# Feeding the first three weight tiles of a mixer from the unnormed input, and reordering VectorE's convolutions

## The edit

The gates tile moves from place 0 to place 8 of the stream: `xc` chunks 0 to 2 are now tiles 0 to 2, the sigmoid half of b 3 and 4, its other half 5 and 6, the last `xc` chunk 7. Tiles 0 to 2 run on the input times the norm's gain, not yet divided by the root mean square; ScalarE puts each chunk into a PSUM bank and copies its high part out, VectorE subtracts for the low part, and VectorE multiplies the three results by the reciprocal root afterwards. The sum of squares comes in the middle of tile 2. The input arrives in four pieces behind the first weight tile, and GpSimd splits that tile in halves. Tiles 3 to 5 open on the normed input. VectorE's order becomes: the norms, the 31-tap convolution, the 4-tap convolutions, the gate rows. On TensorE the token-major tiles 13 and 14 now come ahead of the wait for `xconv` and `rows`. Three small VectorE products of parameters move to a later stage.

```diff
 
     gates = np.zeros((D, P), np.float32)
     gates[:, 0:4], gates[:, 32:36] = w_in[:, 2048:2052], w_in[:, 2052:2056]
+    for c in [8, 9, 10, 6, 7, 4, 5, 11]:
+        add(w_in, chunk(c))
     add(gates, slice(0, P))
-    for c in [8, 9, 10, 11, 6, 7, 4, 5, 12, 13, 14, 15]:
+    for c in [12, 13, 14, 15]:
         add(w_in, chunk(c))
     add_wide(w_in[:, 256:512], 256)
     for c in (0, 1):
...
 
         if name == "mem":
             return self.misc[:, 0, MEM:2 * MEM], self.misc[:, 0, 0:n], [self.misc[:, b, 0:n] for b in (3, 1, 2)]
+        if name == "mix":
+            return self.misc[:, 2], self.misc[:, 1], [self.misc[:, 3], self.misc[:, 1], self.misc[:, 0]]
         fourth = (START[BEFORE_STAGE[name]] + 3) % RING
         return self.misc[:, 2], self.misc[:, 1], [self.misc[:, 3], self.misc[:, 1], self.acc[:, fourth]]
+
+    def square_sums(self, name):
+
+        return self.m["xt"][:, 0] if name == "mem" else self.m["sum_sq"]
 
     def late_bank(self, k):
 
...
         idle_products(4, first % RING)
 
 
-    pe.wait_ge(sem("const_in"), 16)
     def idle_products(n, slot=0):
 
         for _ in range(n):
             mm(acc[:, slot], ones, m["const"][:, 0:S], start=True, stop=True)
 
-    idle_products(1)
-    sum_squares("mix")
-    idle_products(2)
+    def unnormed(k, slots):
+
+        pe.wait_ge(sem("plain_high"), k + 1)
+        for slot in slots:
+            mm(acc[:, slot], m["w_hi"][:, slot, k], y_hi[:, k], start=k == 0, stop=False)
+            mm(acc[:, slot], m["w_lo"][:, slot, k], y_hi[:, k], start=False, stop=False)
+        pe.wait_ge(sem("plain_low"), k + 1)
+        for slot in slots:
+            last = mm(acc[:, slot], m["w_hi"][:, slot, k], y_lo[:, k], start=False, stop=k == KC - 1)
+            if k == KC - 1:
+                last.then_inc(sem("tile_done"), 1)
+
+    pe.wait_ge(sem("warm"), 1)
+    for _ in range(4):
+        mm(acc[:, 3], m["sum_h"][:, 0:P], m["sum_h"], start=True, stop=True)
+    pe.wait_ge(sem("first_half"), 1)
+    for k in range(HALF):
+        unnormed(k, (0,))
+    claim(0)
+    claim(1)
+    for k in range(HALF):
+        unnormed(k, (1,))
+    for k in range(HALF, KC):
+        unnormed(k, (0, 1))
+    claim(2)
+    for k in range(KC):
+        if k == 3:
+            pe.wait_ge(sem("const_in"), 16)
+            sum_squares("mix")
+        unnormed(k, (2,))
+
     def memory_norm(k):
         if k == 6:
             pe.wait_ge(sem("norm_rstd"), 1)
             sum_squares("mem", MEM)
 
-    pair_opening(0, x_hi, x_lo, "norm_high", "norm_ready", 0, 4, 0, memory_norm)
-    stage("mix_in", x_hi, x_lo, 10, at=3)
+    pair_opening(3, x_hi, x_lo, "norm_high", "norm_ready", 0, 3, 2, memory_norm)
+    stage("mix_in", x_hi, x_lo, 7, at=6)
+    tokens(13, 256, x_hi, x_lo, TB)
     pe.wait_ge(sem("xconv"), 4)
     pe.wait_ge(sem("rows"), 2)
     for sb in range(TB):
...
     for sb in range(TB):
         last = turn(misc[:, 0, 16 + 4 * sb:20 + 4 * sb], m["row_em"][0:4, blk(sb)], ident[0:4, 0:4])
     last.then_inc(sem("row_cols"), 1)
-    tokens(13, 256, x_hi, x_lo, TB)
     stage("mix_in", x_hi, x_lo, 2, at=15)
 
     ws = pr.view("wsT").rearrange("p (h t) -> p h t", h=4)
...
             last = turn(acc[:, 3, blk(tb)], m["cell_tok"][:, tb], ident)
         last.then_inc(sem("cell_turned"), 1)
 
-    pe.wait_ge(sem("tile_out"), START["mem_kv"])
+    pe.wait_ge(sem("tile_out"), START["mem_kv"] - 1)
     pe.wait_ge(sem("row_cols_out"), 2)
     cell_in(0)
     for c in range(2):
...
 
 
     logs()
+    act.wait_ge(sem("par_in"), 16)
     for k in range(KC):
-        act.wait_ge(sem("x_in%d" % (k // HALF)), 16)
+        act.wait_ge(sem("x_in%d" % (k // 2)), 16)
+        if k >= 2:
+            act.wait_ge(sem("plain_low"), k - 1)
+        own.link(f(pr.late_bank(k), m["h"][:, k], ACT.Copy, scale=pr.col("norm_mix_g", k)))
+        f(m["y_hi"][:, k], pr.late_bank(k), ACT.Copy).then_inc(sem("plain_high"), 1)
+    for k in range(KC):
         square("mix", k, m["h"])
-    rms_rstd("mix")
+    rstd, summed, _ = pr.norm_banks("mix")
+    act.wait_ge(sem("norm_summed"), 1)
+    rsqrt(m["r_late"], summed, 1.0 / D, RMS_EPS, "r_mix")
+    act.wait_ge(sem("r_mix"), 1)
+    f(rstd, m["r_late"], ACT.Copy).then_inc(sem("norm_rstd"), 1)
     rms_high("mix", m["x_hi"])
     act.wait_ge(sem("mem_in"), 16)
     for k in range(KC):
         square("mem", k, m["mem_in"], MEM)
     rms_rstd("mem", MEM)
-    rms_high("mem", m["mn_hi"], MEM, range(4))
-    act.wait_ge(sem("par_in"), 16)
-    act.wait_ge(sem("tile_done"), 1)
+    act.wait_ge(sem("tile_done"), 3)
+    rms_high("mem", m["mn_hi"], MEM)
+    act.wait_ge(sem("tile_out"), 3)
+    for c in range(2):
+        out(3 + c, (3 + c) % RING, z[:, 2 + c], ACT.Sigmoid)
+    act.wait_ge(sem("tile_out"), 7)
+    out(7, 3, m["xc"][:, 3, CONV_C - 1:])
+    act.wait_ge(sem("tile_done"), 9)
     own.mark(f(z[0:4, 0], acc[0:4, 0], ACT.Identity, bias=pr.col("b_igate", 0, 4)))
     fr, rt = z[0:4, 1], m["row_t"][0:4]
-    out(0, 0, fr, ACT.Identity, src=acc[32:36, 0], bias=pr.col("b_fgate", 0, 4))
-    for c in range(2):
-        out(1 + c, (1 + c) % RING, m["xc"][:, c, CONV_C - 1:])
-    rms_high("mem", m["mn_hi"], MEM, range(4, KC))
-    act.wait_ge(sem("tile_out"), 1)
+    out(8, 0, fr, ACT.Identity, src=acc[32:36, 0], bias=pr.col("b_fgate", 0, 4))
+    act.wait_ge(sem("tile_out"), 9)
     own.link(f(rt, fr, ACT.Abs))
     own.link(f(rt, rt, ACT.Exp, scale=-1.0))
     f(rt, rt, ACT.Ln, bias=1.0).then_inc(sem("row_ln"), 1)
-    out(3, 3, m["xc"][:, 2, CONV_C - 1:])
-    out(4, 0, m["xc"][:, 3, CONV_C - 1:])
-    for c in range(2):
-        out(5 + c, (5 + c) % RING, z[:, 2 + c], ACT.Sigmoid)
+    for c in range(4):
+        out(9 + c, (9 + c) % RING, m["oc_gate"][:, c], ACT.Sigmoid)
     for c in range(4):
         act.wait_ge(sem("xconv_pre"), c + 1)
         f(m["xconv"][:, c], misc[:, c, :], ACT.Silu).then_inc(sem("xconv"), 1)
-    act.wait_ge(sem("tile_out"), 9)
-    for c in range(4):
-        out(9 + c, (9 + c) % RING, m["oc_gate"][:, c], ACT.Sigmoid)
     logs()
     act.wait_ge(sem("row_cols"), 1)
     f(m["g_col"], misc[:, 0, 0:16].rearrange("p (b h) -> p b h", b=TB), ACT.Copy, scale=-1.0)\
...
         dve.wait_ge(sem("norm_high"), before + KC)
         low(KC - 1).then_inc(sem("norm_ready"), 1)
 
-    def rms(name, src, gain, hi, lo, n=S):
+    def rms(name, src, gain, hi, lo, n=S, also=None):
 
         rstd, _, banks = pr.norm_banks(name, n)
 
...
         def low(k):
             return v.tensor_tensor(lo[:, k], banks[k % 3], bf(hi[:, k]), ALU.subtract)
 
-        scaled_chunks(name, scale, low)
+        scaled_chunks(name, scale, low, also)
 
     def residual_rms(name, add):
 
...
         return add
 
 
+    v.memset(m["sum_h"], 1.0).then_inc(sem("warm"), 1)
+    for k in range(KC):
+        dve.wait_ge(sem("plain_high"), k + 1)
+        v.tensor_tensor(m["y_lo"][:, k], pr.late_bank(k), bf(m["y_hi"][:, k]), ALU.subtract).then_inc(sem("plain_low"), 1)
     for k in range(1, KC):
         add_squares("mix", k)
-    dve.wait_ge(sem("par_in"), 16)
-    for j, bias in enumerate(("ln1_b", "ln2_b")):
-        own.mark(v.tensor_scalar(m["alpha_b"][:, blk(j, 16)], pr.view(bias), ALPHA, None, ALU.mult))
-    own.mark(v.tensor_scalar(m["alpha_g"], pr.view("final_g"), ALPHA, None, ALU.mult))
-    rms("mix", h, "norm_mix_g", m["x_hi"], m["x_lo"])
+
+    def unnormed_out(k):
+        if k in (0, 1, 3):
+            t = (0, 1, None, 2)[k]
+            dve.wait_ge(sem("tile_out"), t)
+            dve.wait_ge(sem("tile_done"), t + 1)
+            v.tensor_tensor(m["xc"][:, t, CONV_C - 1:], acc[:, t], m["r_late"], ALU.mult).then_inc(sem("tile_out"), 1)
+
+    dve.wait_ge(sem("r_mix"), 1)
+    rms("mix", h, "norm_mix_g", m["x_hi"], m["x_lo"], also=unnormed_out)
     for k in range(1, KC):
         add_squares("mem", k, MEM)
     own.mark(v.memset(m["b_in"][:, :, 0:CONV_B - 1], 0.0))
...
         return v.scalar_tensor_tensor(dst, src, w, add, ALU.mult, ALU.add)
 
     dve.wait_ge(sem("norm_high"), 2 * KC)
+    for c in range(2):
+        dve.wait_ge(sem("tile_out"), 5 + c)
+        dve.wait_ge(sem("tile_done"), 6 + c)
+        v.tensor_tensor(m["b_in"][:, c, CONV_B - 1:], acc[:, 1 + c], z[:, 2 + c], ALU.mult)\
+            .then_inc(sem("tile_out"), 1)
+    dve.wait_ge(sem("tile_out"), 7)
+    before = own.n
+    for j in range(CONV_B):
+        for c in range(2):
+            if j:
+                own.settle(before + 2 * (j - 1) + c + 1)
+            step = conv_step(misc[:, 2 + c, :] if j < CONV_B - 1 else m["conv_b"][:, c], m["b_in"][:, c, j:j + S],
+                             pr.col("conv_b_w", 2 * j + c), pr.col("conv_b_b", c) if j == 0 else None, misc[:, 2 + c, :])
+            if j < CONV_B - 1:
+                own.mark(step)
+            else:
+                step.then_inc(sem("conv_b"), 1)
+    dve.wait_ge(sem("conv_b"), 2)
     for pair in range(2):
-        dve.wait_ge(sem("tile_out"), 3 + 2 * pair)
```

(57 more changed lines are left out.)

## What the kernel has to compute

```
def rmsnorm(x, g): return x * rsqrt(mean(x*x, -1) + 1e-6) * g

hn = rmsnorm(x, norm_mix_g)
z = hn @ w_in              # columns: 0-511 a, 512-1023 b, 1024-1535 xc, 1536-2047 oc, 2048-2055 gates
y_a = gmlp_spatial_gating(gelu(z_a1), gelu(z_a2), ...)
y_b = conformer_conv(z_b1, z_b2, ...)   # y = causal_dwconv(z_b1 * sigmoid(z_b2), 31 taps); standardize; silu
y_c = mlstm_group(xc, oc, gi, gf, ...)  # xconv = silu(causal_dwconv(xc, 4 taps)); q, k = xconv @ ...; v = xc @ ...
                                        # cell weighted by cumsum(log_sigmoid(gf)) and gi; * sigmoid(oc)
h = x + concat(y_a, y_b, y_c) @ w_out
...                        # cross attention, a gated FFN, and a second block
```

## Where the time went without the edit

| | |
|---|---|
| measured, median of three runs | 1902.25 us (1902.25 to 1903.32) |
| profiled execution, its own time | 1902.24 us |
| its span in the trace | 1900.4 us |
| TensorE busy | 1873.9 us (99%) |
| VectorE busy | 763.0 us (40%) |
| ScalarE busy | 430.3 us (23%) |
| GpSimd busy | 1075.8 us (57%) |
| TensorE busy in the first 12 us, in 12 to 20, 20 to 30 us | 0.52, 7.12, 10.00 us |
| TensorE busy in 60 to 90, 90 to 120, 120 to 150 us | 30.00, 29.31, 30.00 us |
| VectorE busy in 60 to 90, 90 to 120, 120 to 150 us | 22.23, 28.87, 15.05 us |

### One profiled run, no edit

How to read it: one execution, slowest core, us unless ns; L and a number is a source line. 1 busy time by engine, 2 the same in 40 slices (tenths; PEclk the granted TensorE clock), 3 DMA queues, 4 the chain that set the end, 5 groups by cost and what they waited for, 6 DMA issues and landing times.

```text
span 1900.4 us, 24359 instructions
## 1 busy us (share of the span) xinstructions
PE 1873.9 (99%) x8996; PEld 1508.2 (79%) x8996; DVE 763.0 (40%) x1271; ACT 430.3 (23%) x840; POOL 1075.8 (57%) x622
## 2 busy tenths in 40 slices
PE   7999999999999999999999999999999999999998
PEld 5878887888888888876778888887776878888887
DVE  6774432352433433786441212126523471112123
ACT  5223422310000121166140101014414241101020
POOL 5756752576758656520556556664752546666662
PEclk9999999999999999999999999999999999999999
DMA  5323321232323224210222222332321233333331
GB/s 227 110 82 96 102 98 34 89 111 89 111 89 121 91 88 143 78 46 2 84 83 93 95 88 88 94 104 70 110 89 37 75 99 100 99 99 99 100 100 45
DMA packets 47455, 173.78 MB, mean 91 GB/s; under 512 B 5264, under 2 KB 5904, under 8 KB 46736
## 3 DMA queue, kind: packets, MB, share of 16 engines
q1 hardware_dynamic: 46800, 169.54, 27.9%
q10 hardware_dynamic: 576, 3.11, 0.5%
HBM read 170.53 MB, written 2.10 MB: 91 GB/s over the span
## 4 chain that ended last, share of the span: by engine, by line
PE 97%; DVE 2%; ACT 1%; DMA 0%; issue 0%; SPq 0%; DVEq 0%
PE acc L500 17%; PE acc L502 17%; PE acc L501 17%; PE acc L527 6%; PE acc L524 6%; PE acc L523 6%; PE acc L579 1%; PE acc L977 1%; PE acc L580 1%; PE acc L581 1%; PE misc L993 1%; PE acc L1169 1%; PE misc L1013 1%; PE acc L1171 1%; PE acc L1170 1%; PE acc L599 1%
## 5 line engine op out<-in xcount | busy, mean ns | idle before, releaser
L2570 POOL TENSOR_SCALAR w_hi<-raw 128x1024 fp32r<-128x1024 f32 x309 | 334.1, 1081 | 771.9 <-PE acc L527 280.6
L2572 POOL TENSOR_TENSOR w_lo<-raw,w_hi 128x1024 fp32r<-128x1024 f32 x309 | 746.4, 2416 | 25.8
L500 PE MATMUL acc<-x_hi,w_hi 128*128 128x512 f32 x872 | 340.5, 390 | 0.0
L501 PE MATMUL acc<-x_lo,w_hi 128*128 128x512 f32 x872 | 339.3, 389 | 0.0
L502 PE MATMUL acc<-x_hi,w_lo 128*128 128x512 f32 x872 | 339.3, 389 | 0.0
L1924 DVE TENSOR_TENSOR h<-acc,h 128x512 f32<-128x512 f32 x112 | 77.4, 691 | 361.3 <-PE acc L502 230.6
L500 PE MATMUL acc<-y_hi,w_hi 128*128 128x512 f32 x540 | 211.3, 391 | 0.0
L502 PE MATMUL acc<-y_hi,w_lo 128*128 128x512 f32 x540 | 210.1, 389 | 0.0
L501 PE MATMUL acc<-y_lo,w_hi 128*128 128x512 f32 x540 | 210.1, 389 | 0.0
L500 PEld LDWEIGHTS acc<-x_hi,w_hi 128*128 128x128 f32 x872 | 163.7, 188 | 36.9 <-issue 2.6
L502 PEld LDWEIGHTS acc<-x_hi,w_lo 128*128 128x128 f32 x872 | 163.7, 188 | 34.2
(11 more groups left out here) (453 smaller groups left out, 2779.1 us busy)
## 6 DMA issues: line engine op xcount, KB each, us to landing
raw<-weights_dram SPq DMA_DIRECT2D x309, 512.0 KB, 3.6
h<-x_dram SPq DMA_DIRECT2D x2, 1024.0 KB, 6.4
out_dram<-out_tok SPq DMA_DIRECT2D x6, 256.0 KB, 2.1
small<-small_dram SPq DMA_DIRECT2D x1, 1408.0 KB, 16.0
mem_in<-mem_dram SPq DMA_DIRECT2D x1, 1024.0 KB, 13.1
w_cmp<-w_cmp_dram ACTq DMA_DIRECT2D x1, 1024.0 KB, 7.0
small<-small_dram ACTq DMA_DIRECT2D x1, 992.0 KB, 4.9
const<-const_dram SPq DMA_DIRECT2D x1, 640.0 KB, 9.3
```

The lines of the kernel that those rows point to most:

```text
L500: mm(out, m["w_hi"][:, slot, k], hi[:, k], start=k == 0, stop=False)
L501: mm(out, m["w_hi"][:, slot, k], lo[:, k], start=False, stop=False)
L2570: nc.gpsimd.tensor_scalar(hi, m["raw"][:, slot], 1.0, 0.0, ALU.mult, ALU.add).then_inc(sem("weights_high"), 1)
L2572: nc.gpsimd.tensor_tensor(m["w_lo"][:, slot].rearrange("p k n -> p (k n)"), m["raw"][:, slot], bf(hi), ALU.subtract).then_inc(sem("weights ...
```

## On the chip

The edit cost 0.52% of the run time.

The changed kernel takes 1912.8 us (median of five runs, 1911.32 to 1913.46), where the kernel before took 1902.25 us: 1.0052 times as long, 95% interval 1.0041 to 1.0063, or 10.55 us more. The profiled execution took 1912.80 us, its span is 1911.0 us.

A forecast was written before the change was run, and what follows sets the result against it. TensorE was taken to bound the mixer, waiting on VectorE until 55 + 41 + 10.6 + 8, about 115 us: 13 us later than before, plus 1 to 2 us for slower products; forecast 1917 us, range 1910 to 1924.

The forecast's parts named there:

- The opening gains some 3 us by tile 6: Mixer's start on TensorE: tile 6 out at about 54 us instead of 57.3, some 3 us gained.
- TensorE comes to its wait at 99 us: After tiles 7 to 14 (44.9 us), TensorE reaches its wait for convolved chunks and gate rows at about 99 us.
- The long convolution begins at 55 us and takes 41 us: VectorE's 31-tap convolution: begins at about 55 us, when both inputs are out, and takes 41 us.
- The short convolutions take 10.6 us: VectorE's 4-tap convolutions, now behind the long one: 16 steps of 0.66 us, 10.6 us.
- The gate rows take 8 us: VectorE's gate rows, last in its chain: 5.1 us and about 2.9 us for the two instructions before them.
- The wait is 16 us and the cell's work comes 13 us later: TensorE before the cell: stands some 16 us until about 115 us, 13 us later than 102 before.
- The first products behind the pause cost 1 to 2 us: TensorE's first products after the pause may run slower, costing 1 to 2 us.
- Little comes back: Behind the wait: the kernel before lost only about 0.7 us to the late convolution, so little is regained.

## Afterwards

### Why the prediction was right, and by how much it was off

It said slower, 1917 us in a range of 1910 to 1924, because TensorE would stand before the cell until VectorE had done the long convolution, the short ones and the gate rows, in that order. Measured were 1912.8 us against 1902.25, and this is the cause: TensorE stood 11.7 and 1.3 us in front of its row turns, where it did not stand at all before the change. With the long convolution cut from 31 taps to 9 in both kernels, which leaves 29 us of VectorE's work out, the wait was gone and the changed kernel took 1898.15 us against 1902.6: so the rest of the change costs less than the opening gains, and 4 us are won when VectorE's chain does not stand in the way.

Step by step:

- The opening gains some 3 us by tile 6. It was 4.6 us, and 5.4 us by the end of tile 14; of that some 0.7 us are the row turns, which stood ahead of tile 13 before. Too small.
- TensorE comes to its wait at 99 us. It came at 96.8 us.
- The long convolution begins at 55 us and takes 41 us. It began at 53.85 and took 41.0 us.
- The short convolutions take 10.6 us. They took 10.8 us.
- The gate rows take 8 us, as in the trace of the kernel before. They took 4.6 us (105.67 to 110.3). This is the term of the sum that was mis-sized most, and with the earlier start it brought the chain's end to 110.3 and not 115 us. In the changed kernel they ran while GpSimd stood (from 100.5 to 119.2 us it has no instruction); whether that made them short is not shown.
- The wait is 16 us and the cell's work comes 13 us later. The wait was 13.0 us, and the work behind it (tile 15) begins 8.8 us later than before the change, at 110.83 and not at 102.02 us.
- The first products behind the pause cost 1 to 2 us. Twelve of them ran at half clock, 0.43 us apart and not 0.23, and tiles 15 and 16 took 2.6 us longer.
- Little comes back, as the kernel before lost only 0.7 us to the late convolution. The 0.7 us came back, but they were not the convolution's: TensorE stood there for ScalarE to take tile 16 out, and still did with the convolution cut to nine taps and done by 87 us. The change lifted that wait. Behind it nothing came back: the cell's first product came 10.6 us later (8.8 + 2.6, less 0.8 in front of the cell), and the end 10.55 us later.

A reader could conclude that VectorE's order is all that is wrong. Two other orders did not bear that out. With the short convolutions and the rows ahead of the long one again the kernel took 1907.6 us, still 5 us slower than before the change, and TensorE now stood 7.5 us for the long convolution; with two of the short convolutions ahead of it and the other two and the rows behind its twelfth tap it took 1909.42 us, with waits of 2.5 and 4.4 us. In both the gate rows took 10 us and not 4.6, and a granted clock of 0.50 behind the waits cost another 2.7 and 4.6 us, so how much a better order could win is open. In the changed kernel VectorE makes the low parts for the first three tiles and rescales them, and has the memory's norm done at 50.2 and not at 40.3 us; the 4-tap convolutions that it ran from 40.5 to 52.5 us before the change fall behind that. The opening wins TensorE 5 us and takes up time that VectorE had free, and then TensorE waits for VectorE.

The slow products behind the pause come from the clock that fell in it. With the pause nearly filled by products of constants the granted clock stayed at 1.00 and the cell began 2.0 us earlier; but a later stage then ran some 4 us at 0.56 to 0.59, the kernel took 1912.07 us, and why that stage lost its clock is open. The page "TensorE: Matmul & The Clock Gate" of the Trainium skill says in "What's actually happening" that the default state is throttled and that activity releases it; the traces agree at the pause (0.50 with TensorE idle, 1.00 with it filled).

### What to carry to other kernels

When a busy engine is to start sooner, add up what its feeder must do between the new start and the first result that is waited for: here 56 us of VectorE's work, of which the last quarter was wanted first. Put the results that are waited for first ahead of long work that is wanted late, and then look whether the total still fits; where it didn't here, another order moved the wait to a later reader. Shortening the suspected chain in the new and in the old kernel, side by side, tells cheaply whether it is that chain.

### What the hardware showed that was not expected

The gate rows are the same five instructions on four partitions everywhere, yet took 4.6 us in the changed kernel, 10 us in the two kernels with the short work put ahead of the long convolution or between its taps, and 8 us before the change. In the kernel with all the short work ahead, VectorE's and GpSimd's timelines show one of them:

```profile
77.84 2.72 DVE L2052 TENSOR_TENSOR row_em<-row_F,row_M 4x512 f32<-4x512 f32 x1
...
76.83 3.19 POOL L2623 TENSOR_TENSOR w_lo<-raw,w_hi 128x1024 fp32r<-128x1024 f32 x1
```

The subtraction that makes `row_em`, 0.68 us in the changed kernel, takes 2.72 us and ends at 80.56, 0.54 us behind GpSimd's split, which began first and ended at 80.02 and itself took 3.19 instead of its usual 2.4 us. With the rows put between the taps it is the same: 2.72 us, ended at 91.17, GpSimd at 90.62; and with nine taps: 2.70 us, ended 0.54 us behind GpSimd. Of the `v` norm that the gating waited 4.4 us for, one sum took 3.56 us instead of 1.42, again beside a split (121.98 to 124.57 us). It looks as if VectorE waits until GpSimd's instruction is over. No run tries this by itself. The page "SBUF — State Buffer" of the Trainium skill says in "Who interferes with whom" that a VectorE instruction with two SBUF inputs contends with a GpSimd instruction that reads SBUF, over a pair of ports that is an exclusive lock; these rows agree, and the convolution steps, whose running sum lies in PSUM, keep 0.66 us each in every trace, whether GpSimd splits or not.

The granted clock also fell where TensorE counts as busy all the time: to 0.52 in the gating of the kernel with nine taps, 5.5 us earlier in time but with the same products as before the change, where it stayed at 1.00. TensorE's busy share alone does not tell the granted clock.
